# Gating of a group moved by one tile and its operand split spread over four tiles, in a streaming-encoder block with a dense expert stage

## What was changed

For the groups 2 to 14 the multiplication by the gates moves from the step of the second U tile (j = 1) to that of the third (j = 2). The four pieces of the split, which all stood in the step behind the gating (j = 2), now stand one each in the steps j = 3, 4, 5 and 6. Group 0, 1 and 15 keep their places. Nothing else is edited.

```diff
-GATES_AT = [("U", AHEAD - 1, GROUP - 1), ("V", 0, 3)] + [("U", _g + 1, 1) for _g in range(2, GROUPS - 1)]
+GATES_AT = [("U", AHEAD - 1, GROUP - 1), ("V", 0, 3)] + [("U", _g + 1, 2) for _g in range(2, GROUPS - 1)]
 GATES_AT += [("V", GROUPS - 2, 1)]
-PIECES_AT = {TILES.index(at) + (1 if at[0] == "U" and at[1] >= AHEAD else 0): [(_g, i) for i in range(GROUP // 2)]
-             for _g, at in enumerate(GATES_AT) if _g not in (1, GROUPS - 1)}
+PIECES_AT = {TILES.index(GATES_AT[0]): [(0, i) for i in range(GROUP // 2)]}
+for _g in range(2, GROUPS - 1):
+    PIECES_AT.update({TILES.index(GATES_AT[_g]) + 1 + i: [(_g, i)] for i in range(GROUP // 2)})
```

## The program it belongs to

```python
def peer_ffn(h, wq, keys, u_tab, v_tab):
    ...                                          # top-16 product keys -> expert, gates
    def block(args):
        xt, it, gt = args
        u = jnp.take(u_tab, it, axis=0)
        act = jax.nn.gelu(jnp.einsum('pd,pkd->pk', xt, u)) * gt
        vv = jnp.take(v_tab, it, axis=0)
        return jnp.einsum('pk,pkd->pd', act, vv)
    ...
```

## The kernel as it stood

| | before |
|---|---|
| median of 3 runs | 3540.6 us (3540.57 to 3542.26) |
| profiled execution, its own time | 3544.36 us |
| profiled execution, span | 3542.6 us |
| granted TensorE clock, mean | 0.975 of full |
| PE busy | 3294.9 us (93%) |
| DVE busy | 2863.0 us (81%) |
| ACT busy | 1038.6 us (29%) |
| DMA | 1071.93 MB, mean 303 GB/s |
| chain that ended last | PE 51%, DVE 32%, DMA 8%, issue 6%, ACT 2%, POOL 1% |

### Its profile

How to read it: one execution, slowest core, us unless ns; L and a number is a source line. 1 busy time by engine, 2 the same in 40 slices (tenths; PEclk the granted TensorE clock), 3 DMA queues, 4 the chain that set the end, 5 groups by cost and what they waited for, 6 DMA issues and landing times.

```text
span 3542.6 us, 56410 instructions
## 1 busy us (share of the span) xinstructions
PE 3294.9 (93%) x24502; PEld 2868.1 (81%) x24502; DVE 2863.0 (81%) x3400; ACT 1038.6 (29%) x1127; POOL 989.1 (28%) x516
## 2 busy tenths in 40 slices
PE   8999999899989996688999887989999999999998
PEld 6899987788768886643888776879989988998997
DVE  3885645489999769966699887889999999999997
ACT  2552223210123001100100342334444444444443
POOL 0000000012321432222122113344444444454451
PEclk9999999999999999898999998999999999999999
DMA  3442225498888997679788669999999999999996
GB/s 137 143 143 85 85 85 191 187 344 308 303 329 334 400 411 260 210 296 411 281 328 329 250 258 367 350 352 381 393 378 388 393 388 387 387 398 389 387 409 248
DMA packets 177271, 1071.93 MB, mean 303 GB/s; under 512 B 16256, under 2 KB 49152, under 8 KB 49408
## 3 DMA queue, kind: packets, MB, share of 16 engines
q0 software_dynamic: 73728, 536.90, 39.1%
q1 hardware_dynamic: 100992, 514.64, 37.9%
q10 hardware_dynamic: 2304, 16.78, 1.2%
HBM read 1047.29 MB, written 20.97 MB: 302 GB/s over the span
## 4 chain that ended last, share of the span: by engine, by line
PE 51%; DVE 32%; DMA 8%; issue 6%; ACT 2%; POOL 1%; DVEq 0%; SPq 0%; ACTq 0%
PE bank L715 11%; DVE gath L1392 7%; PE bank L1013 5%; PE bank L1015 5%; PE bank L1014 5%; DVE acc L1398 5%; PE bank L751 4%; DMA gath<-in_peer_u,pick_i 3%; PE bank L711 2%; PE bank L985 2%; PE bank L987 2%; PE bank L986 2%; PE bank L712 2%; PE bank L713 2%; DVE ring_r L1843 1%
## 5 line engine op out<-in xcount | busy, mean ns | idle before, releaser
L1935 POOL DMA_INDIRECT gath<-in_peer_v,pick_i x256 | 642.7, 2511 | 865.4 <-DVE acc L1398 769.5
L715 PE MATMUL bank<-hT,ring 128*128 128x256 f32 (+1 forms) x3680 | 809.5, 380 | 5.8 <-ACT hT L1118 3.0
L1935 POOL DMA_INDIRECT gath<-in_peer_u,pick_i x256 | 346.2, 1352 | 1621.9 <-DVE dots L1392 882.5
L715 PEld LDWEIGHTS bank<-hT,ring 128*128 128x128 f32 x3680 | 694.3, 190 | 110.4 <-ACT hT L1118 3.2
L1392 DVE CUSTOM_DVE_ANT_0 gath<-gath,h 128x2048 f32<-128x2048 f32 x256 | 583.3, 2291 | 80.0 <-DMA gath<-in_peer_u,pick_i 74.3
L1398 DVE SCALAR_TENSOR_TENSOR acc<-gath,gates,acc 128x2048 f32<-128x2048 f32 x256 | 600.5, 2346 | 18.4 <-DMA gath<-in_peer_v,pick_i 16.8
L985 PE MATMUL bank<-h_r,S_r 128*128 128x256 f32 x1664 | 469.6, 282 | 16.7 <-DVE ring_r L1843 11.1
L986 PE MATMUL bank<-hT_r,S_r 128*128 128x256 f32 x1664 | 467.8, 281 | 0.0
L1013 PE MATMUL bank<-S_r,yT_r 128*128 128x512 f32 x1024 | 401.5, 392 | 34.0 <-issue 20.5
L1015 PE MATMUL bank<-S_r 128*128 128x512 f32 x1024 | 400.0, 391 | 0.0
L1843 DVE TENSOR_TENSOR ring_r<-ring,S_r 128x2048 fp32r<-128x2048 f32 x142 | 324.5, 2285 | 40.9 <-ACT S_r L1333 40.9
(11 more groups left out here) (317 smaller groups left out, 5362.3 us busy)
## 6 DMA issues: line engine op xcount, KB each, us to landing
ring<-in_w_in SPq DMA_DIRECT2D x96, 1024.0 KB, 5.0
ring<-in_peer_uT SPq DMA_DIRECT2D x84, 1024.0 KB, 10.1
ring<-in_peer_v SPq DMA_DIRECT2D x78, 1024.0 KB, 8.2
ring<-in_wq SPq DMA_DIRECT2D x64, 1024.0 KB, 6.9
ring<-in_w_out SPq DMA_DIRECT2D x32, 1024.0 KB, 6.2
ws<-in_peer_v SPq DMA_DIRECT2D x24, 1024.0 KB, 8.0
ws<-in_peer_uT SPq DMA_DIRECT2D x22, 1024.0 KB, 10.7
S<-in_peer_v SPq DMA_DIRECT2D x22, 1024.0 KB, 8.2
```

Source lines behind the costliest of these rows:

```text
L715: mm = pe.matmul(banks[i % 4][:, 0:n], ring[:, slot, k * P:(k + 1) * P], rhs(k), start=(k == 0), stop=(k == KT - 1))
L1935: pool.indirect_dma_start(gath[:, slot, :], None, A[("peer_u", "peer_v")[table]], bass.IndirectOffsetOnAxis(ap=pick_i[:, b, k:k + 1], axis ...
```

## Timing with the edit

The edit hardly moved the run time (-0.2%).

The kernel after takes 3534.6 us (median of 20 runs, 3525.5 to 3541.8); the kernel before, timed beside it, 3540.4 us (20 runs, 3536.7 to 3555.2). The ratio is 0.998 with a 95% interval of 0.9972 to 0.9987: faster by 5.8 us of the medians (0.16%), with the ratio on the line of 0.2% itself. The profiled execution took 3538.5 us by its own time, with a span of 3536.7 us.

The account below looks back on a forecast made before the run. PE was taken to bound the dense stage, with DVE and the DMA engines close behind. Removing 15.2 us of PE's waits gives 3540.6 - 15.2 = 3525 us; keeping about two thirds, 10 us, gives 3530 us, range 3519 to 3542 us.

Parts of the forecast that it names:

- TensorE sets the pace, except behind the gating where VectorE does: Dense stage: PE busy 89.20 of 89.80 us in a whole group; behind one gating DVE 22.30 of 23.00, PE 20.21.
- the 15.2 us of waits in U tiles: PE's waits for low parts in U tiles over the stage, 11.1 + 2.9 + 1.2 us, expected to be covered.
- TensorE stand still at the sixth U tile: Behind the gating, 2.28 us of gating and 2.49 us of pieces delay the sixth U tile's low part, so PE stops.
- the gating's place with 2.28 us for the fifth U tile: The fifth U tile's low part goes ahead of the moved gating and so comes 2.28 us earlier.
- a third of the gain would be given back: Of the 15.2 us gain over the stage, about two thirds, 10 us, was kept, giving 3530 us.
- The likeliest case: Whole kernel: faster by over 0.2%, chance 0.56; within 0.2% had 0.36, slower 0.08.
- later tiles arriving late in the V segments: PE frees buffers sooner, but loads already fill the DMA engines at 387 GB/s, so part of the gain is lost.
- VectorE might wait for the piece's high part in odd tiles: ACT makes it after the tanh; DVE stands some 0.7 us twice a group, thirteen groups lose 18 us: about 3552 us.

## Afterwards

### Why the prediction was near in the time, and wrong about what comes back

Main cause: a tile's low part, which VectorE makes by a subtraction, has to be done before TensorE starts the tile. Spreading the four pieces of the activations' split over four steps takes 1.8 us of VectorE work (three pieces) from ahead of the low part of the seventh U tile, where TensorE waited in every group. Its waits for low parts in U tiles fall from 15.2 to 3.7 us, and the thirteen U segments become 15.6 us shorter; but the same VectorE work then stands ahead of the first V tiles, V segments give back 8.5 us, and the kernel ends 5.8 us faster (ratio 0.998, 0.9972 to 0.9987).

**That TensorE sets the pace, except behind the gating where VectorE does: right.** A U segment of a steady group went from 46.33 us, with a wait of 0.6 us for a low part in it, to 45.35 us without a wait.

**That the 15.2 us of waits in U tiles would go: right for most, and near in the sum by luck.** 3.7 us stay, in the two groups whose fourth U step holds two gathered rows. Three sizes were off and nearly cancelled: 11.5 of the 15.2 us went; a further 1.3 us at a fifth U tile, which the profile puts down to ScalarE's copy L1280, was a wait for a low part too (that ended at 2875.71 us, TensorE started at 2875.86) and went as well; and a segment is longer by more than the wait that the profile shows, 0.98 us for 0.60. So the U segments gained 15.6 us. The tile was misnamed: the prediction has TensorE stand still at the sixth U tile; it was the seventh in all thirteen groups, and in four of them, for 0.3 to 0.9 us, the sixth as well. The first matmul of a seventh tile in PE's timeline before (in brackets the idle time ahead of it and what ended it):

```profile
3070.90 0.36 PE L985 MATMUL bank<-h_r,S_r 128*128 128x256 f32 x1 [0.60 <-DVE ring_r L1843]
```

In the other nine groups no wait shows at the sixth. The seventh tile's low part is the one that three pieces left: it starts 18.40 us behind the first pair's GELU before and 16.60 after, 1.8 us sooner, more than the 0.6 us of most waits. That this tile is the one that waits also decides which part of the change works: with the gating moved alone the kernel took 3542.3 us beside 3542.2 before, with the pieces spread alone 3535.8. The prediction credited both parts, the gating's place with 2.28 us for the fifth U tile.

**That a third of the gain would be given back: too little.** It kept "about two thirds, 10 us", for 3530 us; 5.8 us stayed, 3534.6 us, inside the range of 3519 to 3542. Of the 15.6 us gained in U segments the V segments 2 to 15 gave back 8.5, over half. The likeliest case was a gain of more than 0.2%; the interval of the ratio, 0.13 to 0.28%, leaves open whether it was reached. The third was worked out from no row, so that the time came out near is luck in part. This is the step that failed, in size and in cause.

**That it would be given back by "later tiles arriving late in the V segments": wrong.** It is VectorE's own queue. The change moves its operations, and removes none. From the last operation of the first pair's GELU to the third V tile's low part and the start of the operation behind it, VectorE's timeline before reads:

```profile
3050.07 0.69 DVE L1825 SCALAR_TENSOR_TENSOR S<-S 128x512 f32<-128x512 f32 x1 [0.70 <-ACT S L1288]
...
3090.32 2.29 DVE L1843 TENSOR_TENSOR ring_r<-ring,S_r 128x2048 fp32r<-128x2048 f32 x1
3092.53 2.35 DVE L1398 SCALAR_TENSOR_TENSOR acc<-gath,gates,acc 128x2048 f32<-128x2048 f32 x1
```

and after:

```profile
3044.68 0.69 DVE L1826 SCALAR_TENSOR_TENSOR S<-S 128x512 f32<-128x512 f32 x1 [0.70 <-ACT S L1289]
...
3084.93 2.28 DVE L1844 TENSOR_TENSOR ring_r<-ring,S_r 128x2048 fp32r<-128x2048 f32 x1
3087.13 2.35 DVE L1399 SCALAR_TENSOR_TENSOR acc<-gath,gates,acc 128x2048 f32<-128x2048 f32 x1
```

From the start of the first line to that of the last it is 42.46 and 42.45 us. TensorE needs that low part two V tiles, 10.9 us, into the segment. Counted from the same GELU operation that is 43.1 us before (the V segment starts at 3082.3 us) and, as it no longer stops in U, 42.2 us after (3076.0 us): before there were some 0.6 us to spare, after it is late. In this group the U segment became 0.97 us shorter (46.32 to 45.35) and the V segment 0.54 longer (43.53 to 44.07). PE's timeline after, at the first matmul of that tile:

```profile
3087.27 0.50 PE L1014 MATMUL bank<-S_r,yT_r 128*128 128x512 f32 x1 [0.25 <-DVE ring_r L1844]
```

Three runs show that it is this and not the loads. With half of each gathered row of the V table left out, so that the DMA engines ran at 296 GB/s in place of 388 to 390, the change still gained 15.3 us in U and gave back 9.4 in V (3516.4 us without it, 3507.6 with it). When, beside that, one gathered row a group was moved out of the U segment, 2.26 us of VectorE work, V's waits went, V segments 2 to 15 fell from 623.2 to 612.5 us and the kernel took 3498.6 us. Late loads are there too, as single waits of 3 to 8 us in the V segments of both kernels that went with the half gathers, but they are not what the change runs into. They do bar the next step: the same row moved with full gathers gave 3543.1 us, as rows then came late (25.1 us of VectorE's waits in place of 1.7) and TensorE waited for VectorE's sums instead. A row moved in the kernel before, with full gathers, gave 3541.6 us: there the U segments gained 15.1 us, and the V segments, up to TensorE's waits for those sums, lost 16.4; VectorE waited 48.5 us for high parts of tiles, 35.6 us without the move.

**That VectorE might wait for the piece's high part in odd tiles, 0.7 us twice a group: did not happen.** In the trace after the change none of the 52 pieces of these groups waits; each starts as the operation ahead of it ends.

The Trainium skill, page "Perfetto Trace Analysis", section "Optimization Strategy", says to look for the gaps on the busiest engine within a regime and for what blocks it there. The traces agree: the gap of 0.60 us at the seventh U tile is ended by VectorE's low part, and it closes when that comes sooner. The same queue then opened a new gap of 0.25 us four tiles later.

### What to carry to other kernels

When one in-order engine feeds another, list the feeder's operations with the time at which the fed engine needs each result, and add up the work ahead of every such deadline, not only of the one that is missed now. Reordering moves work from before one deadline to before the next; what it can gain is bounded by what the next deadline has to spare. Here the waits ended when work was taken out of the stretch, and the time fell only where what that work depends on (the gathered rows) came in time at its new place. A deadline can also be one that the program sets: here TensorE waits for the low part ahead of a tile's first product, which reads the high part alone. No run moved that wait.

### What the runs showed of the hardware

With half of each gathered row of the V table left out, almost a quarter of the DMA bytes of the stage went (8 of some 34 MB a group). In the kernel before, the rate fell from 388 to 296 GB/s and the share of the DMA engines from 0.98 to 0.82, and the tiles landed sooner: the median time from issue to landing of a 1 MB tile went from 8.2 to 6.0 us for the V table and from 10.1 to 5.7 us for the U table. A single wait of TensorE at the start of the first V segment went from 20.5 to 10.4 us, in the kernel after from 19.4 to 10.4. The half rows gave the kernel before 0.74% (ratio 0.9926).

On VectorE a 128x2048 subtraction lasts 2.28 us and a 128x512 one 0.68 us, and in a full queue the next operation starts 2.20 and 0.60 us after its start: four pieces hold the queue for 2.41 us where one subtraction of the same 2048 columns holds it for 2.20. The Trainium skill, page "VectorE: DVE Perf Modes", section "The TRN2 errata — SBUF-src ops pay a fixed extra latency per instruction", gives (N+151)/0.96 ns for an fp32 addition of two tensors with N columns, 2291 and 691 ns at 2048 and 512. The trace agrees: the durations of the subtractions here are within 0.02 us of it.
